# Another order of the first three tiles in a recurrent encoder layer on eight cores

### Which function is being tuned?

```python
def layer(x, pool_hist, n_valid, S0, ...):
    h = rmsnorm(x, g_pre_mix)
    z = h @ w_in                                # 1024 -> 2560
    u, zq, zf, zi, zg = jnp.split(z, ...)       # 512 columns each
    y_pool = pool_mix(...)                      # trailing means over 2/4/8/16 frames, 128x128 map per group
    q = silu(zq); fgate = lb + (1 - lb) * sigmoid(zf); kin = (1 - lb) * sigmoid(-zf)
    S1, o = hgrn_run(S0, to_heads(q), to_heads(kin), to_heads(zi), to_heads(log(fgate)))
    y_hg = rmsnorm(o, g_hg_norm) * silu(zg)     # 4 heads of 128
    x = x + rmsnorm(concat([y_pool, y_hg]) @ w_out, g_post_mix)
    h2 = rmsnorm(x, g_pre_ffn)
    f = (silu(h2 @ w_gate) * (h2 @ w_up)) @ w_down   # 1024 -> 2816 -> 1024
    return x + rmsnorm(f, g_post_ffn), new_pool, S1

def hgrn_chunk(S0, q, k, v, logf):
    b = jnp.cumsum(logf, axis=2)
    attn = einsum('bhtk,bhsk,bhtsk->bhts', q, k, exp(b_t - b_s) for s <= t)
    o = attn @ v + (q * exp(b)) @ S0
    S1 = exp(b_last) * S0 + (k * exp(b_last - b)).T @ v
```

### What does the change do?

The functions that built the order of the first tiles (plan_start, plan_a, plan_b and their helpers) are gone. In their place stands one list, START, with all items up to the point ahead of tile 3's output products (F, 3, 0, 0). What follows it is the old order: the rest of cycle(2), then cycle(3) and on. The items are the same, and what an item does is unchanged. By stages:

- Start: tile 1's first norm runs part by part, each with its transposes behind it; the forget products (W f) of tile 1 come first and together, then those of q, with the gate work among them. Other items of tiles 1, 0 and 2 are mixed anew.
- Tile 2's gate work: GA and GB of head 0 stand among tile 1's output products, behind the first forget product, and those of head 1 right ahead of tile 1's gate products. Before, all eight stood among the first nine gate products.
- Tile 2's recurrence: from U 1,6 to U 1,18. Before, it was spread from the 25th item of plan_a on in steps of 1.5, so that its end stood behind U 1,21.
- XL 3 (tile 3's input) stands behind G 1,5; before, behind the 29th of plan_a's 55 main items. Two buffers of the ring end there.
- Tile 3's input projection: its products stand among the down projection's in another order, and its first one (W q) already among tile 2's output products.

```diff
--- before.py
+++ after.py
-def mix2(t):
-    out = [[("NK", t, 0), ("C", t, 0)]]
-    for j in range(4):
-        pieces = sub_pieces(t, j)
-        if j > 0:
-            pieces[2] = pieces[2] + [("OY", t, j - 1)]
-            pieces[4] = pieces[4] + [("TL", t, j - 1)]
-        if j + 1 < 4:
-            pieces[6] = pieces[6] + [("NK", t, j + 1)]
-        pieces[7] = pieces[7] + [("E", t, j)]
-        out += pieces
-    out += [[], [], [("OY", t, 3)], [], [("TL", t, 3)]]
-    return out
-
...
-def plan_start():
-    return [
...
-        ("W", 2, "q", 2), ("W", 2, "u", 2), ("W", 2, "u", 3), ("N2T", 1, 3), ("W", 2, "g", 3),
-        ("N2T", 0, 0), ("W", 2, "q", 3),
-    ]
-
-
-def plan_a(p, NT):
-    main = []
-    for fc in range(NFC):
-        if p == 1 and fc % 2 == 0:
-            main.append(("H", 0, fc // 2))
-        main += [("G", p, fc), ("U", p, fc)]
-    per = 2 if p == 1 else 1
-    side = {}
-    t1, t2 = p + 1, p + 2
-    if p == 1:
-        f3 = w_units(2, "f")[3]
-        side = {0: [("GA", 2, 0)], 2: [("GB", 2, 0), f3], 6: [("GA", 2, 1)], 8: [("GB", 2, 1)], 12: [("GA", 2, 2)],
-                14: [("GB", 2, 2)], 18: [("GA", 2, 3)], 20: [("GB", 2, 3)]}
-        spread(side, mix2(2), 24, 1.5)
-    elif t1 <= NT:
-        spread(side, mix2(t1), 0, 1)
-    if t2 <= NT:
-        side.setdefault(28 if p == 1 else 12 if p == 2 else 2, []).append(("XL", t2))
-        for j in range(4):
-            side.setdefault(per * (18 + 3 * j), []).extend([("N1S", t2, j), ("N1R", t2, j)])
-            side.setdefault(per * (20 + 3 * j), []).append(("N1C", t2, j))
-            side.setdefault(per * (23 + 3 * j), []).append(("N1T", t2, j))
-    return merge(main, side)
...
-def plan_b(p, NT):
-    t1, t2 = p + 1, p + 2
-    main = []
-    side = {}
-    if t1 <= NT:
-        for j in range(4):
-            main += [("F", t1, j, 0), ("F", t1, j, 1)]
-        for j in range(4):
-            side.setdefault(2 * j + 1, []).append(("FQ", t1, j))
-            side.setdefault(2 * j + 3, []).append(("FR", t1, j))
-            side.setdefault(2 * j + 5, []).append(("N2S", t1, j))
-            side.setdefault(2 * j + 7, []).append(("N2C", t1, j))
-            side.setdefault(2 * j + 9, []).append(("N2T", t1, j))
-    withw = t2 <= NT
-    order_w = [None, "q", "f", "v", "u", "g"]
...
+START = [
+    ("N1S", 1, 0), ("N1R", 1, 0), ("N1S", 1, 1), ("N1S", 1, 2), ("N1C", 1, 0), ("N1T", 1, 0), ("N1R", 1, 1),
+    ("N1C", 1, 1), ("N1T", 1, 1), ("N1R", 1, 2), ("N1S", 1, 3), ("N1R", 1, 3), ("N1C", 1, 2), ("N1T", 1, 2),
+    ("N1C", 1, 3), ("N1T", 1, 3), ("W", 1, "f", 0), ("W", 1, "f", 1), ("W", 1, "f", 2), ("W", 1, "f", 3),
+    ("W", 1, "q", 0), ("GA", 1, 0), ("GB", 1, 0), ("N1S", 0, 0), ("N1R", 0, 0), ("W", 1, "q", 1), ("N1C", 0, 0),
...
+    ("N2S", 1, 2), ("N2S", 1, 3), ("GB", 2, 0), ("SO", 0, 1), ("W", 2, "f", 1), ("N2C", 1, 2), ("FQ", 0, 0),
+    ("W", 2, "q", 1), ("W", 2, "q", 2), ("N2T", 1, 1), ("W", 2, "u", 2), ("N2C", 1, 3), ("W", 2, "u", 3),
+    ("FR", 0, 0), ("N2T", 1, 2), ("N2S", 0, 0), ("W", 2, "q", 3), ("N2T", 1, 3), ("N2C", 0, 0), ("E", 2, 0),
+    ("GA", 2, 1), ("GB", 2, 1), ("W", 2, "f", 2), ("W", 2, "f", 3), ("W", 2, "g", 3), ("G", 1, 0), ("N2T", 0, 0),
+    ("U", 1, 0), ("G", 1, 1), ("U", 1, 1), ("H", 0, 0), ("G", 1, 2), ("U", 1, 2), ("H", 0, 1), ("GA", 2, 2),
+    ("GB", 2, 2), ("G", 1, 3), ("H", 0, 2), ("U", 1, 3), ("GA", 2, 3), ("GB", 2, 3), ("G", 1, 4), ("G", 1, 5),
+    ("XL", 3), ("U", 1, 4), ("U", 1, 5), ("G", 1, 6), ("G", 1, 7), ("H", 0, 3), ("NK", 2, 0), ("U", 1, 6),
+    ("C", 2, 0), ("A", 2, 0), ("P", 2, 0), ("N1S", 3, 0), ("U", 1, 7), ("N1R", 3, 0), ("NK", 2, 1), ("O", 2, 0),
+    ("H", 0, 4), ("Q", 2, 0), ("G", 1, 8), ("OS", 2, 0), ("A", 2, 1), ("U", 1, 8), ("Z", 2, 0), ("C", 2, 1),
+    ("OY", 2, 0), ("G", 1, 9), ("N1S", 3, 1), ("NK", 2, 2), ("G", 1, 10), ("U", 1, 9), ("N1R", 3, 1), ("N1C", 3, 0),
+    ("O", 2, 1), ("A", 2, 2), ("H", 0, 5), ("TL", 2, 0), ("Q", 2, 1), ("G", 1, 11), ("NK", 2, 3), ("H", 0, 6),
+    ("P", 2, 1), ("N1T", 3, 0), ("OS", 2, 1), ("N1S", 3, 2), ("U", 1, 10), ("U", 1, 11), ("G", 1, 12), ("G", 1, 13),
+    ("N1R", 3, 2), ("Z", 2, 1), ("OY", 2, 1), ("N1S", 3, 3), ("U", 1, 12), ("O", 2, 2), ("N1C", 3, 1), ("N1C", 3, 2),
+    ("U", 1, 13), ("G", 1, 14), ("U", 1, 14), ("C", 2, 2), ("N1T", 3, 1), ("Q", 2, 2), ("H", 0, 7), ("G", 1, 15),
+    ("U", 1, 15), ("A", 2, 3), ("P", 2, 2), ("Z", 2, 2), ("OS", 2, 2), ("H", 0, 8), ("OY", 2, 2), ("E", 2, 1),
+    ("C", 2, 3), ("G", 1, 16), ("G", 1, 17), ("N1R", 3, 3), ("E", 2, 2), ("U", 1, 16), ("N1C", 3, 3), ("O", 2, 3),
+    ("Q", 2, 3), ("OS", 2, 3), ("OY", 2, 3), ("P", 2, 3), ("Z", 2, 3), ("TL", 2, 1), ("E", 2, 3), ("U", 1, 17),
+    ("H", 0, 9), ("TL", 2, 2), ("G", 1, 18), ("U", 1, 18), ("G", 1, 19), ("G", 1, 20), ("H", 0, 10), ("TL", 2, 3),
+    ("U", 1, 19), ("U", 1, 20), ("G", 1, 21), ("U", 1, 21), ("F", 2, 0, 0), ("F", 2, 0, 1), ("FQ", 2, 0),
+    ("N1T", 3, 2), ("FR", 2, 0), ("F", 2, 1, 0), ("F", 2, 1, 1), ("N1T", 3, 3), ("FQ", 2, 1), ("FR", 2, 1),
...
+    ("FQ", 3, 0), ("N1T", 4, 3),
+]
...
 def plan(NT):
-    out = plan_start()
-    out += plan_a(1, NT) + plan_b(1, NT)
-    for p in range(2, NT + 1):
+    out = list(START)
+    second = cycle(2, NT)
+    out += second[second.index(("F", 3, 0, 0)):]
+    for p in range(3, NT + 1):
         out += cycle(p, NT)
     out.append(("HO",))
```

More of the change, by code:

```diff
@@ L138, in flat @@
-def flat(groups):
-    return [it for g in groups for it in g]
-def plan_start():
-    return [
[32 rows of a table removed]
-    ]
-def plan_a(p, NT):
-    main = []
-    for fc in range(NFC):
-        if p == 1 and fc % 2 == 0:
-            main.append(("H", 0, fc // 2))
-        main += [("G", p, fc), ("U", p, fc)]
-    per = 2 if p == 1 else 1
-    side = {}
-    t1, t2 = p + 1, p + 2
-    if p == 1:
-        f3 = w_units(2, "f")[3]
-        side = {0: [("GA", 2, 0)], 2: [("GB", 2, 0), f3], 6: [("GA", 2, 1)], 8: [("GB", 2, 1)], 12: [("GA", 2, 2)],
-                14: [("GB", 2, 2)], 18: [("GA", 2, 3)], 20: [("GB", 2, 3)]}
-        spread(side, mix2(2), 24, 1.5)
-    elif t1 <= NT:
-        spread(side, mix2(t1), 0, 1)
-    if t2 <= NT:
-        side.setdefault(28 if p == 1 else 12 if p == 2 else 2, []).append(("XL", t2))
-        for j in range(4):
-            side.setdefault(per * (18 + 3 * j), []).extend([("N1S", t2, j), ("N1R", t2, j)])
-            side.setdefault(per * (20 + 3 * j), []).append(("N1C", t2, j))
-            side.setdefault(per * (23 + 3 * j), []).append(("N1T", t2, j))
-    return merge(main, side)
@@ L204, in plan_b @@
-def plan_b(p, NT):
-    t1, t2 = p + 1, p + 2
-    main = []
-    side = {}
-    if t1 <= NT:
-        for j in range(4):
-            main += [("F", t1, j, 0), ("F", t1, j, 1)]
-        for j in range(4):
-            side.setdefault(2 * j + 1, []).append(("FQ", t1, j))
-            side.setdefault(2 * j + 3, []).append(("FR", t1, j))
-            side.setdefault(2 * j + 5, []).append(("N2S", t1, j))
-            side.setdefault(2 * j + 7, []).append(("N2C", t1, j))
-            side.setdefault(2 * j + 9, []).append(("N2T", t1, j))
-    withw = t2 <= NT
-    order_w = [None, "q", "f", "v", "u", "g"]
[L219 to L231, removed]
-        for j in range(4):
-            main.append(("D", p, nh, b, j))
-            if b == 2:
-                side.setdefault(len(main) - 1, []).append(("DQ", p, nh, j))
-            if wu:
-                main.append(wu[j])
-            if wb == "u" and j == 3 and t2 == NT:
-                main += [("WT", t2), ("UO", t2)]
-            if b == 2 and nh == 1:
-                side.setdefault(len(main) - 1, []).append(("DX", p, j))
-            if wb == "f":
-                at = len(main) - 1 + 2 * j
-                side.setdefault(at, []).append(("GA", t2, j))
-                side.setdefault(at + 2, []).append(("GB", t2, j))
-                if dma2(t2):
-                    side.setdefault(at + 4, []).append(("NK", t2, j))
-    if p == NT:
-        for j in range(4):
-            for b in range(3):
-                main.append(("D", p, 1, b, j))
-            side.setdefault(len(main) - 1, []).extend([("DQ", p, 1, j), ("DX", p, j)])
-    return merge(main, side)
```

### What did one profiled run look like?

The page is one execution under the profiler, slowest core; times in us unless marked ns, Lnnn a source line. Parts: engine busy times, 40 slices in busy tenths (PEclk is TensorE's granted clock), DMA queues, the critical chain, the costliest instruction groups (busy, mean ns, idle before and its releaser), DMA issues.

```text
span 2805.4 us, 44063 instructions; the slowest of 8 cores (2794.4 to 2805.4 us)
## 1 busy us (share of the span) xinstructions
PE 2733.8 (97%) x14112; PEld 1278.6 (46%) x14112; DVE 1452.8 (52%) x2572; ACT 948.2 (34%) x2262; POOL 648.7 (23%) x1162
## 2 busy tenths in 40 slices
PE   6897999999999999999999999999999999999998
PEld 3444444444444444444444444444444444444443
DVE  4464545556455455545646555554645555564422
ACT  4633323333333333333323332333333333333211
POOL 4431221313122131212213122131312213131100
PEclk9998999999999999999999999999999999999999
DMA  9398597675767657676665766567576755755553
GB/s 188 123 189 202 158 238 209 177 220 162 235 158 225 170 185 220 172 227 164 209 197 161 233 176 221 169 189 207 168 222 176 225 170 175 227 155 196 153 205 117
DMA packets 256283, 531.07 MB, mean 189 GB/s; under 512 B 183983, under 2 KB 186893, under 8 KB 208826
## 3 DMA queue, kind: packets, MB, share of 16 engines
q1 hardware_dynamic: 243162, 469.53, 56.1%
q0 software_dynamic: 12896, 58.72, 8.9%
HBM read 452.86 MB, written 59.34 MB: 183 GB/s over the span
## 4 chain that ended last, share of the span: by engine, by line
PE 89%; DMA 6%; DVE 2%; issue 1%; POOL 1%; ACT 1%; SPq 0%; DVEq 0%; POOLq 0%; ACTq 0%
PE psum L1043 40%; PE psum L1072 21%; PE psum L897 11%; PE psum L1028 8%; PE psum L903 7%; DMA wgu_s<-ring 2%; DMA ring<-w_gu 1%; DMA wdn_s<-ring 1%; DMA ring<-w_in 1%; DMA ring<-wgu_s 1%; PE psum L985 1%; DVE tB L1359 0%; PE psum L1000 0%; PE psum L973 0%; DVE fb L1365 0%
## 5 line engine op out<-in xcount | busy, mean ns | idle before, releaser
L1043 PE MATMUL psum<-actF,ring 128*128 128x512 bf16 x5536 | 1229.9, 380 | 8.7 <-ACT th L1126 3.2
L1043 PEld LDWEIGHTS psum<-actF,ring 128*128 128x128 bf16 x5536 | 533.7, 98 | 626.6 <-issue 15.9
L1072 PE MATMUL psum<-ring,hT 128*128 128x512 bf16 x2816 | 635.6, 379 | 1.0 <-DVE fb L1488 1.0
L1467 DVE TENSOR_TENSOR hT<-sgate,psum 128x512 bf16<-128x512 bf16 x352 | 241.5, 687 | 644.8 <-PE psum L1043 635.8
L1227 ACT ACTIVATE sgate<-psum 128x512 bf16<-128x512 f32 x352 | 210.1, 597 | 785.5 <-PE psum L1043 785.5
L1072 PEld LDWEIGHTS psum<-ring,hT 128*128 128x128 bf16 x2816 | 274.8, 98 | 333.8 <-issue 4.4
L897 PE MATMUL psum<-actT,ring 128*128 128x512 bf16 x1536 | 356.3, 381 | 2.7 <-DVE actT L1291 1.5
L1522 POOL TENSOR_SCALAR stat<-stat 128x1 f32<-128x1 f32 (+1 forms) x260 | 71.6, 276 | 1231.9 <-ACT junk L1186 670.4
L897 PEld LDWEIGHTS psum<-actT,ring 128*128 128x128 bf16 x1536 | 150.3, 98 | 184.7 <-issue 7.5
L903 PE MATMUL psum<-ring,actT 128*128 128x512 bf16 x960 | 220.3, 379 | 0.9 <-ACT qf L1120 0.9
L1028 PE MATMUL psum<-ring,yT 128*128 128x512 bf16 x960 | 211.5, 381 | 0.0
(11 more groups left out here) (201 smaller groups left out, 2445.9 us busy)
## 6 DMA issues: line engine op xcount, KB each, us to landing
ring<-wgu_s SPq DMA_DIRECT2D x163, 1024.0 KB, 6.7
ring<-win_s SPq DMA_DIRECT2D x70, 1024.0 KB, 6.2
ring<-wdn_s SPq DMA_DIRECT2D x60, 1024.0 KB, 5.9
xb<-x SPq DMA_DIRECT2D x64, 512.0 KB, 10.4
ring<-wout_s SPq DMA_DIRECT2D x30, 1024.0 KB, 6.1
y<-xb POOLq DMA_DIRECT2D x60, 512.0 KB, 10.0
ring<-wdn_s SPq DMA_DIRECT2D x30, 768.0 KB, 4.8
ring<-w_gu POOLq DMA_DIRECT2D x10, 1024.0 KB, 17.2
```

The source lines that it names most:

```text
L1043: ins = h.matmul(bank(it)[:, 0:T], sv[:, 0 if k == "G" else 1, kc, lo:lo + 128], actF_of(t)[:, kc, 0:T], start=(kc == 0), stop=(kc == 7))
L1072: ins = h.matmul(bank(key)[0:P, :], hT_of(t)[:, fc, j * 128:j * 128 + P], sv[:, f, :], start=(fc == 0), stop=(fc == NFC - 1))
L1467: h.tensor_tensor(hT_of(t)[:, fc, 0:T], sgate[g % 2][:, 0:T], bank(it)[:, 0:T], ALU.mult).then_inc(S["u_hm"], 1)
```

### How long did it take before?

| | |
|---|---|
| time, median of 3 executions | 2810.51 us (2808.54 to 2944.34) |
| profiled execution | 2806.97 us |
| its span, slowest core (core 5) | 2805.4 us (2794.4 to 2805.4 over the cores) |
| PE busy | 2733.8 us (97%) |
| DVE, ACT, POOL busy | 1452.8, 948.2, 648.7 us |
| granted TensorE clock, mean of core 5 | 0.989 |
| chain that ended last | PE 89%, DMA 6%, DVE 2% |

### What was expected?

TensorE, busy 97% of the span, was taken to bound the kernel. Gains of 15 + 4 + 3 + 1 = 23 us from 2810.5 us gave 2787 us, with a range of 2770 to 2806 us.

### Did it help?

Faster: a run takes 1.0% less time than it did.

The changed kernel takes 2781.1 us, the median of its four executions, and the kernel before 2809.7 us, with a fourth execution beside the three it had: 28.6 us less, a ratio of 0.990 (0.988 to 0.992). The slowest core's span fell from 2805.4 to 2779.2 us.

The account below looks back on a forecast made before the run.

Parts of the forecast that it names:

- 15 of the 17 idle us of the hole are taken back: Between 240 and 280 us, where yhg's transposes wait for VectorE: the new list takes back 15 of 17 idle us.
- 4 us of the clock: TensorE's low clock from 260 to 300 us loses about 5 us; the new list takes back 4 of them.
- The start gives 3 us, open in sign: Before 100 us another 34 us are idle, much perhaps held by loads: 3 us of gain, open in sign.
- The small waits behind 300 us give 1 us: TensorE's small waits behind 300 us, in the part the new list covers: 1 us of gain.
- The way to the other side, weights that come late, two waits of 8 us: Earlier tile 3 input loads take ring buffers; two 8 us block waits plus 7 us at the start use up the gain.

### Why was the prediction right, and where its terms were off?

The main cause of the gain is that TensorE no longer runs out of products at the end of tile 2's recurrence. Before, tile 1's gate and up products ended at 257 us while two parts of the recurrence were left, and TensorE waited three times for the normalized output yhg, 12.1 us in all. With the recurrence placed among those products, the idle time from tile 1's gate products to tile 2's output products fell from 20.3 to 3.1 us on core 5. With the new start and the early gate work of two heads in place but the recurrence spread as before, the waits for yhg were all there, and cores 4 to 7 took 2794.8 us on a chip where with the whole change they took 2777.3 us (the kernels 2799.9 and 2782.2 us): these 17.5 us are what the move of the recurrence brings, with the other items of that stretch and the next one in the new order too.

The prediction was 2787 us with 2770 to 2806 us; the time was 2781.1 us. Point by point:

- *15 of the 17 idle us of the hole are taken back.* Right: between 240 and 280 us the idle time of core 5 fell from 17.1 to 0.7 us. The place alone carried only part of it: with nothing but the recurrence moved in the old list, cores 4 to 7 gained 12.0 us, one wait of 2.9 us for yhg was left, and 5.9 us of new waits came up ahead of tile 2's output products, for transposed rows and for tile 3's norm. The changed list gives the recurrence more room, from up product 6 instead of 9, and has the last transposes of tile 3's norm behind the first output products. Which of the two removes the waits was not tried.
- *4 us of the clock.* The kind of cost was right, and the size is 2.9 us in that stretch. The granted clock from tile 1's gate products to tile 2's output products went from 0.89 to 0.98, and in the stretch where TensorE had been busy 6.95 of 20 us it went from 0.50, which is its level of 1.2 GHz, to 1.00. The 2.9 us also hold two dips that the forecast did not have and that nearly cancel (an estimate of 1.6 to 1.7 us each, from how much longer the products behind the two pauses took): one of 0.83 from 160 to 180 us is gone, and one of 0.91 from 220 to 240 us is new. The low clock behind the hole, 0.91 from 280 to 300 us, is gone as well, but 0.83 from 380 to 400 us came in its place. The Trainium skill (TensorE: Matmul & The Clock Gate, "What's actually happening") has the clock set by how busy the array has been of late, with 1.2 and 2.4 GHz as its two levels. From 160 us on the trace agrees: the lowest clock stands where TensorE idled most. In the first 20 us it does not show this, as the row has 1.00 with TensorE busy 4.05 us.
- *The start gives 3 us, open in sign.* The sign was right and the size half of it. The starts of tile 1's gate products came 4.0 us earlier in the median core with 1.7 us more of work ahead of them, so 5.7 us. With the new start and the early gate work ahead of the old rest, cores 4 to 7 were 5.3 us faster (ratio 0.997), but that holds more than the start: 4.4 us of it, the gain of the gate work behind it, and a loss of 3.5 us after tile 2's output products.
- *A part that the prediction did not count: the early gate work.* With the scans of tile 2's first two heads and forget product 3 put back among tile 1's first gate and up products, the kernel took 2785.8 against 2782.2 us (3.1 us more in cores 4 to 7). ScalarE then waits 7.7 us until VectorE's scans free a buffer for the forget product, the gate products queue behind it, and TensorE waits 3.5 and 1.6 us. The kernel before had this wait too, 3.2 us near 168 us on all eight cores, with the clock at 0.83: 3.2 of the 20.3 idle us of that stretch are this and not the hole. In the changed list those scans come ahead of the gate products.
- *The small waits behind 300 us give 1 us.* Wrong in sign: from tile 2's to tile 3's output products the changed kernel needs longer, with one wait of 5.9 to 8.1 us for a gate and up block and the clock at 0.83 behind it. With the old order in that stretch, behind the new one up to tile 2's output products, the wait was gone and the stretch took 187.6 instead of 191.4 us, though the whole kernel was only 1.3 us faster (24.1 against 22.8 us of gain, on two chips).
- *The way to the other side, weights that come late, two waits of 8 us.* The forecast pointed at the time from 160 to 220 us, where the DMA engines are full (a share of 0.99 to 1.03 in the changed kernel too); no such wait came there. One came among tile 2's gate and up products, near 383 us, of 5.9 to 8.1 us on core 5, and once instead of twice.

The terms add up thus, by the medians of the cores' starts. The first stretch gives 4.0 us, and 1.7 us for the product that moved into it: 5.7 us. The second gives 27.1 - 4.0 = 23.1 us, less the 2.6 us of work that moved out of it: 20.5 us. The third loses 27.1 - 22.3 = 4.8 us, less 0.9 us of transposes that moved into it: 3.9 us. 5.7 + 20.5 - 3.9 = 22.3 us, as the spans' median fell by 22.4 us (2799.1 to 2776.7 us). The forecast had 3 us, 15 + 4 = 19 us, and a gain of 1 us for these three. That its sum of 23 us meets the 22.4 us of the median core so closely is luck in part: the first two gave 4.2 us more than forecast, partly through the gate work that it had not counted, and the third 4.9 us less. The time is that of the slowest core, and it fell by more, 28.6 us. The slowest core lay 6.3 us above the median before and 2.5 us after. The forecast took one core's rows for the time, and this evening out of the cores was no term of it.

What stays open: the parts alone do not add up. The new start with the early gate work gave 5.3 us in front of the old rest, the new rest behind the old start 10.7 us, and the whole 22.8 us. Where the latter two lists join, a wait of 4.6 us and the low clock behind it (an estimate of 1.4 us, from eight products that took 3.27 instead of 1.89 us) are 6.0 of the missing 6.8 us; the rest was not isolated. Of the 3.1 us that are still idle between tile 1's gate and tile 2's output products, 2.4 us are one pause near 225 us for which the trace names no releaser.

### What carries over to other kernels?

When the engine that bounds a kernel has one hole, look at what is left over at the end of its big products: a chain that goes back and forth between engines has to end while there are still products to run beside it. Moving the chain alone brought 12.0 of 22.8 us here, since other small items (tile 3's norm, the gate scans) still made TensorE wait. So look through the waits again after each move. An item that holds a scarce buffer, as the gate scans do, can delay the bounding engine through a third one that stands in order behind it: worth 3.1 us here. The Trainium skill (Perfetto Trace Analysis, "Optimization Strategy") says to look for the gaps of the contended engine and for the instruction that ends each; here three rows with the same releaser, 12.1 us, named the largest part of what the change brought.

### What was not expected of the hardware?

- The part of the program that was left alone took 2335.1 to 2335.6 us on each of the eight cores, in the records of before and after, though the cores came to it up to 11 us apart. The spread between the cores (2794.4 to 2805.4 us before) arises ahead of it, where most of TensorE's idle time lies (62 of 72 us on core 5 before), and was smaller in the changed kernel (2772.6 to 2779.2 us). With the new start and the hole still there it was 2788.8 to 2800.5 us.
- A wait has a second price in the clock. Core 5 was idle 3.2 us of the stretch from 380 to 400 us, the end of a wait of 5.9 us that had begun at 377 us, and the granted clock of the stretch was 0.83: the 32 products behind the wait took 8.8 us, where 32 others took 7.1 us at full clock.
